# Encoder layer with a mixture of experts: the two fullest experts visited at 22 and 23, and the first weight piece split after the memory tiles

## What was changed

The ranks get other visits. Before, visits 8 and 9 have ranks 26 and 27, visits 14 and 15 have 30 and 31 (the fullest), visits 20 and 21 have 28 and 29, visits 26 and 27 have 24 and 25. After, visits 14 and 15 have 28 and 29, and visits 22 and 23 have 30 and 31; the emptier experts fill the places between in the same rising order. On ScalarE and on VectorE, the first piece of slab `xk0` is split after all four half tiles of the memory and no longer between the second and the third.

```diff
             ranks(0, 8, 1, [[1, 8]], 0)
-            for place, rank in ((10, 8), (16, 12), (22, 16), (28, 20)):
-                ranks(place, place + 4, 1, [[1, 4]], rank)
-            for place, rank in ((8, 26), (14, 30), (20, 28), (26, 24)):
+            for place, rank, end in ((10, 8, 14), (16, 12, 22), (24, 18, 26), (28, 20, 32)):
+                ranks(place, end, 1, [[1, end - place]], rank)
+            for place, rank in ((8, 26), (14, 28), (22, 30), (26, 24)):
                 ranks(place, place + 2, 1, [[1, 2]], rank)
...
-            for i in range(2):
+            for i in range(4):
                 tile_hi("memT", i, memT_hi)
-            split_hi("xk0", range(0, 1))
-            for i in range(2, 4):
-                tile_hi("memT", i, memT_hi)
-            split_hi("xk0", range(1, PIECES))
+            split_hi("xk0")
...
-            for i in range(2):
+            for i in range(4):
                 tile_lo("memT", i, memT_hi, memT_lo)
-            split_lo("xk0", range(0, 1))
-            for i in range(2, 4):
-                tile_lo("memT", i, memT_hi, memT_lo)
-            split_lo("xk0", range(1, PIECES))
+            split_lo("xk0")
```

More of the change, by code:

```diff
@@ L643, in my_jobs, with split_hi @@
                 return [i for i, job in enumerate(JOBS[name]) if EVAC[job] == "A"]
-            def split_hi(name, pieces=range(PIECES)):
+            def split_hi(name):
                 i = SLABS.index(name)
@@ L651, in split_hi @@
                     act.wait_ge(job_done, LAST[SLABS[i - 2]] + 1)
-                for c in pieces:
+                for c in range(PIECES):
                     if i == 0:
```

## What the kernel has to compute

```python
for g in range(N_GROUPS):            # 4
    for e in range(EXPERTS_PER_GROUP):   # 8
        hid = jax.nn.silu(xt @ w_gate[g, e]) * (xt @ w_up[g, e])
        y = y + ((gate[:, g, e:e + 1].astype(hid.dtype) * hid) @ w_down[g, e]).astype(jnp.float32)
```

## The kernel as it stood

| what | value |
|---|---|
| time, median of 3 | 1001.45 us (1001.41 to 1001.81) |
| profiled execution | 1000.41 us, its span 998.7 us |
| TensorE busy (PE) | 951.0 us, 95% |
| VectorE, ScalarE busy | 438.5 us, 268.7 us |
| HBM read | 248.89 MB |
| `in_w_gate`, `in_w_up`, `in_w_down` loads | 64 each, of 1024 KB |
| rows of the experts' results written by GpSimd's queue | 4.20 MB |
| second-set gate and down products | 3 of 35 (35 evictions at L1379 for 32 visits) |
| PE waits for a DMA after 470 us | 1.6 us once for `in_w_up`, 1.1 us once for `y_dram` |
| from the gather (L1776) of one visit to the next, visits 16 to 17 | 758.17 - 744.53 = 13.64 us |
| the same, visits 30 to 31 | 958.42 - 943.70 = 14.72 us |
| gather of the two visits ahead of visits 14 and 15 | 3.89 and 3.87 us (16 matmuls each), of others 2.07 us (8) |

### Its profile

One profiled execution on the slowest core, in us unless ns is written; L12 is line 12 of the kernel. 1 busy time (PEld: TensorE's weight loads), 2 busy tenths in 40 slices (PEclk: granted clock), 3 DMA queues, 4 the chain that ended last, 5 costly groups with the idle time before them and its releaser, 6 DMA issues.

```text
span 998.7 us, 16102 instructions
## 1 busy us (share of the span) xinstructions
PE 951.0 (95%) x5204; PEld 596.0 (60%) x5205; DVE 438.5 (44%) x1137; ACT 268.7 (27%) x559; POOL 72.5 (7%) x114
## 2 busy tenths in 40 slices
PE   6989999899899998999999999999999999999995
PEld 6778887567688985788444444444444444444453
DVE  3963223676558336367344333332233323333327
ACT  3433112867540233112211111111111111111110
POOL 0100000400002000022010000000000000000001
PEclk9999999999999999999999999999999999999998
DMA  9753222103212212148399999999989999999945
GB/s 343 258 163 111 85 85 93 66 19 99 86 34 105 88 32 81 50 190 336 101 373 421 420 420 421 423 421 422 389 321 425 421 424 421 422 422 422 423 183 230
DMA packets 56335, 255.91 MB, mean 256 GB/s; under 512 B 9376, under 2 KB 11424, under 8 KB 31712
## 3 DMA queue, kind: packets, MB, share of 16 engines
q1 hardware_dynamic: 50464, 248.60, 62.6%
q0 software_dynamic: 2752, 4.20, 1.2%
q10 hardware_dynamic: 3072, 2.46, 0.8%
HBM read 248.89 MB, written 11.34 MB: 261 GB/s over the span
## 4 chain that ended last, share of the span: by engine, by line
PE 83%; DVE 7%; DMA 4%; ACT 3%; issue 2%; POOL 1%; SPq 0%; DVEq 0%; POOLq 0%
PE PS L1851 22%; PE PS L1861 11%; PE PS L1461 9%; PE PS L1462 9%; PE PS L1463 9%; PE PS L1776 7%; DMA units<-in_w_up 3%; PE PS L1568 2%; PE PS L1584 2%; PE PS L1790 2%; PE PS L1902 1%; PE PS L1683 1%; PE PS L1555 1%; PE PS L1853 1%; PE PS L1671 1%
## 5 line engine op out<-in xcount | busy, mean ns | idle before, releaser
L1853 PE MATMUL PS<-units,Q 128*64 128x512 f32 x560 | 246.4, 593 | 0.0
L1851 PE MATMUL PS<-units,Q 128*64 128x512 f32 x416 | 183.2, 593 | 1.6 <-issue 1.6
L1861 PE MATMUL PS<-units,Q 128*64 128x512 f32 x280 | 126.5, 596 | 5.9 <-DVE Q L1389 5.9
L1863 PE MATMUL PS<-units,Q 128*64 128x512 f32 x280 | 127.0, 598 | 0.0
L1851 PEld LDWEIGHTS PS<-units,Q 128*64 128x64 f32 x416 | 56.5, 137 | 112.2 <-issue 112.0
L1374 DVE TENSOR_TENSOR Q<-lnB,PS 64x256 f32<-64x256 f32 x70 | 26.8, 422 | 142.6 <-ACT lnB L881 142.6
L881 ACT ACTIVATE lnB<-PS 64x256 f32<-64x256 f32 x70 | 23.1, 382 | 221.4 <-PE PS L1853 221.4
L1861 PEld LDWEIGHTS PS<-units,Q 128*64 128x64 f32 x280 | 35.7, 136 | 68.8 <-issue 66.9
L1853 PEld LDWEIGHTS PS<-units,Q 128*64 128x64 f32 x560 | 76.1, 137 | 0.0
L1461 PE MATMUL PS<-aT_hi,w_hi 128*128 128x512 f32 (+1 forms) x200 | 71.4, 357 | 0.0
L1462 PE MATMUL PS<-aT_lo,w_hi 128*128 128x512 f32 (+1 forms) x200 | 71.0, 355 | 0.0
(11 more groups left out here) (273 smaller groups left out, 1619.8 us busy)
## 6 DMA issues: line engine op xcount, KB each, us to landing
units<-in_w_up SPq DMA_DIRECT2D x64, 1024.0 KB, 17.0
units<-in_w_down SPq DMA_DIRECT2D x64, 1024.0 KB, 14.9
units<-in_w_gate SPq DMA_DIRECT2D x48, 1024.0 KB, 15.9
H<-in_w_gate SPq DMA_DIRECT2D x16, 1024.0 KB, 16.1
units<-in_w_in SPq DMA_DIRECT2D x4, 2048.0 KB, 8.3
units<-in_xkv SPq DMA_DIRECT2D x3, 2048.0 KB, 14.3
units<-in_w_out SPq DMA_DIRECT2D x2, 2048.0 KB, 7.7
units<-in_xq SPq DMA_DIRECT2D x2, 2048.0 KB, 8.2
```

What stands on the lines that cost most here:

```text
L1851: nc.tensor.matmul(PS[0:HALF, s, :], xgT(u)[:, k, slots], gate[:, k, :], start=(k == 0), stop=(k == KC - 1))
L1853: last = nc.tensor.matmul(PS[HALF:P, s, :], xgT(u)[:, k, slots], up_w(u)[:, k, :], start=(k == 0), stop=(k == KC - 1))
L1861: nc.tensor.matmul(PS[0:HALF, 5 + s, :], hidT(u)[:, k, slots], down_w(u)[:, k, 0:512], start=(k == 0), stop=(k == FC - 1))
L1863: last = nc.tensor.matmul(PS[HALF:P, 5 + s, :], hidT(u)[:, k, slots], down_w(u)[:, k, 512:1024], start=(k == 0), stop=(k == FC - 1))
```

## A guess before measuring

TensorE sets the experts' pace, only just, and waits when the weights' DMA queue falls too far behind. From 1001.45 us, plus 6.1 us of waits, minus 0.5 us at the start: 1007.0 us, range 1003.5 to 1009.5 us.

## On the chip

Run time stayed within half a per cent, up by 0.41%.

| kernel | median us | runs | ratio to before (95% interval) |
|---|---|---|---|
| before | 1001.63 | 1001.41 to 1003.49 (6) | 1 |
| after | 1006.0 | 1004.63 to 1009.75 (6) | 1.0041 (1.0026 to 1.0057) |

The change costs 4.4 us by the medians, 0.26 to 0.57% by the interval. The profiled execution of after is its longest one, 1009.75 us with a span of 1008.0 us, so the difference of the two spans would overstate the loss. Instead the visits are compared, from the gather of visit 0 to the gather of visit 31; both traces have the same work in between.

What follows compares the result with a forecast made beforehand.

Steps and rivals of the forecast that it cites:

- The waits at the end: At visits 30 and 31: the 3.9 us of waits go, as the last eight visits have a rested queue.
- The pace at which the queue falls behind: Among light pairs: DMA needs 30.4 us, TensorE 28.05 us, so the queue falls about 2.4 us further behind per pair.
- The first wait: At visit 14: the same 2.8 us wait as before visit 30, the queue having been full as long.
- The rest: Three more light pairs after visit 14, before the gathers at visits 20 and 21: 3 x 2.4 = 7.2 us of waits.
- the loss forecast for the experts: Among the experts: 10.0 us of waits against 3.9 us, a loss of 6.1 us.
- The start: At the first product, behind the last memory tile's low part: the new order lets it begin some 0.5 us earlier.
- The other side: Backlog stays under the limit up to visit 22, only 3.9 and 0.5 us go: 997.1 us; faster by over 0.2%: 0.12.

## Afterwards

### Why the prediction was right, and where two of its terms missed

**The main cause.** The change moves the two fullest experts, the full pair, from visits 14 and 15 to 22 and 23. (A third expert with more than 64 tokens stands at visit 0 in both kernels.) The pair gives TensorE 25.7 us of work beyond that of light visits, for no further weights, and is the time in which the weights' queue catches up. With it eight visits later the queue's backlog reaches its limit first, and TensorE waits 8.5 us for weights between visits 14 and 20, where it waited 3.8 us, at visits 28 to 31. That is 473.30 us from the first visit's gather to the last one's in place of 468.57 us. With the down loads of either order cut to a quarter (the down products then use what stood in the buffer), the waits are gone in both: 464.81 us with the pair at 14 and 464.78 us at 22, 997.96 and 998.02 us for the kernels. With the new places and the old start the kernel took 1007.34 us, and with the new start and the old places 1000.74 us, beside 1001.7 us for the kernel before.

**The waits at the end.** The prediction said that the 3.9 us of waits in front of visits 30 and 31 go, since the queue is rested there. They went: the last seven steps of after take 97.84 us, the pace of visits that wait for nothing.

**The pace at which the queue falls behind.** It was put at 2.4 us for a pair of visits, from 12.8 MB at 422 GB/s, 30.4 us, against 28.05 us on TensorE. After, visits 16 and 20 are 787.33 - 726.15 = 61.18 us apart, 30.6 us for a pair, 2.5 us over TensorE's own pace. This held. The Trainium skill, HBM Reference, section Specifications (TRN2), gives about 358 GB/s for a core when both of a pair stream and about 425 GB/s for one that streams alone; this kernel's 422 GB/s agrees with the second.

**The first wait.** The prediction put 2.8 us at visit 14, as many as at visit 30 before, since the queue had been full for as long. This term was too large. The first row of the timeline of after is the gather of visit 13, the second that of visit 14:

```profile
680.06 0.50 PE L1770 MATMUL PS<-h_hi,picked 128*128 128x512 f32 x1
...
695.36 0.50 PE L1770 MATMUL PS<-h_hi,picked 128*128 128x512 f32 x1
```

They are 15.30 us apart where 14.43 is the pace, so the wait in front of visit 14 is 0.9 us. It was 1.2 us with the full pair at visits 18 and 19, and 1.9 us with the new places and the old start, so it varies by about 1 us from one trace to another, but 2.8 us came in none. The rest followed at the pace forecast: from visit 14 to 20 three pairs lost 7.7 us, where 7.2 had been put. The steps add to 8.6 us of waits (8.5 us by the whole stretch) in place of 10.0, and the loss forecast for the experts, 6.1 us, is 4.7 us in the trace.

The 2.8 us from which the term was copied were not a first wait. The gathers of visits 27 to 30 before, by the timeline:

```profile
898.37 0.50 PE L1776 MATMUL PS<-h_hi,picked 128*128 128x512 f32 x1
...
912.91 0.50 PE L1776 MATMUL PS<-h_hi,picked 128*128 128x512 f32 x1
...
927.43 0.50 PE L1776 MATMUL PS<-h_hi,picked 128*128 128x512 f32 x1
...
943.63 0.50 PE L1776 MATMUL PS<-h_hi,picked 128*128 128x512 f32 x1
```

The steps are 14.54, 14.52 and 16.20 us, which is 0.1, 0.9 and 1.8 us too long, so the limit was reached at visits 28 and 29 and the 2.8 us hold more than one wait. Nor had the queue been full for as long. In windows of 5 us, the kernel before moves 334 GB/s from 740 us and 423 GB/s from 745 us on, which is 199 us ahead of the gather of visit 30. The changed kernel moves 365 GB/s from 510 us and 418 GB/s from 515 us on, 180 us ahead of the gather of visit 14. At 2.5 us for 28.05 us these 18 us are worth 1.6 us, an estimate, of the 1.9 us by which the term was too large. No run varies that length alone, so this part of the account is not shown.

**The start.** The prediction gave 0.5 us back, because the first product would begin that much earlier. It does, at 11.90 us in place of 12.44 us, and nothing of it is seen in the time: with the new start and the old places the kernel has the ratio 0.9999 to before (0.9988 to 1.0010). In the two profiled executions the gain is turned round by TensorE's clock. In the trace of before the granted clock is 0.50 from 14 to 15 us and 1.00 from 16 to 17 us, the levels 1.2 and 2.4 GHz, and the starts of the products are 0.21 us apart in the first stretch and 0.12 us in the second. The shorter step begins at 15.56 us before, but at 17.59 us after: two products of after, with their starts 0.12 us apart,

```profile
17.59 0.28 PE L1457 MATMUL PS<-memT_hi,w_lo 128*128 128x256 f32 x1
17.71 0.28 PE L1455 MATMUL PS<-memT_hi,w_hi 128*128 128x256 f32 x1
```

By 17.59 us before has begun 31 of these products and after 26, and five of them at 0.12 us are the 0.6 us by which its first result is copied later. With the old start, too, the shorter step began at 16.83, 17.20, 17.68 and 18.33 us in other runs, so the moment varies on its own. Whether the 0.5 us is there on average stays open; the runs can't tell 0.05%.

**The other side.** The way to a faster kernel was that the backlog before visit 22 stays under its limit, for 997.1 us. With lighter loads, and so with no backlog at the limit, the kernel with the pair at 22 and the old start takes 998.02 us. With the full weights the backlog does not stay under its limit.

**The sum.** 1007.0 us were forecast and 1006.0 us measured. The waits were put 1.4 us too high, and the start was credited with 0.5 us that did not arrive. The two errors partly cancel, so the nearness of the sum is in part luck; that the loss comes from waits for weights in front of the later pair is not.

### What to carry to other kernels

When the weights' queue is a little slower than the compute it feeds, every stretch with extra compute is a refill, and its place decides which waits are spared: what counts is how long the queue runs full before it and after it, in steps, until the backlog uses up the time between asking for a buffer and needing it. Here 8 us of the refill were idle with the pair at 14 and 7.4 us at 22, while the waits went from 3.8 to 8.5 us; a pair at 18 with 3.7 us was no better than one at 14. Moving the extra compute later spares waits behind its new place, and is paid for with those that build up in front of it; here the payment was larger.

### What was not expected of the hardware

The granted clock of a stretch and the pace of the products can disagree at the start. The windows view of after (stretch, us, busy us with matmuls, granted clock, DMA share, GB/s):

```profile
12.00:14.00 2.00, 2.00 (x10) 1.00 1.05 386
14.00:16.00 2.00, 2.00 (x11) 1.00 1.05 386
...
65.00:69.00 4.00, 4.00 (x13) 0.57 0.02 4
...
180.00:185.00 5.00, 3.26 (x18) 0.64 0.32 125
185.00:190.00 5.00, 5.00 (x34) 0.68 0.00 0
```

and of before:

```profile
12.00:14.00 2.00, 1.56 (x7) 0.53 1.05 387
...
65.00:69.00 4.00, 4.00 (x19) 1.00 0.01 4
...
180.00:185.00 5.00, 5.00 (x38) 0.72 0.01 5
185.00:190.00 5.00, 4.64 (x40) 1.00 0.00 0
```

From 12 to 16 us after shows 1.00 while its products are 0.21 us apart, the pace for which before shows 0.53 from 12 to 14 us and 0.50 from 14 to 15 us. Where clocks are compared at the start, the distance of equal products is the safer reading. The Trainium skill, TensorE: Matmul & The Clock Gate, section Seeing it yourself, warns that the clock's events in a trace have been unreliable; this trace agrees, by the numbers above.

The stretch from 65 to 69 us follows one in which TensorE was busy for 3.04 us of 5, in both kernels. After it, TensorE ran at 2.4 GHz in the trace of before (granted clock 1.00) and mostly at 1.2 GHz in that of after (0.57), with 13 matmuls in place of 19 in those 4 us; four traces of the experiments, with the old start and the new, show the same fall, and one with the old start does not. From 180 us on the clock is lower for 5 us before and for 10 us after, by the rows above.

The two traces that have both the fall at 65 us and the 10 us at 180, of the whole change and of the new start alone, have their first gather at 493.71 and 493.72 us. The other five have it from 489.85 to 492.56 us. That the clock's falls make this difference is likely, but no run separates them from the rest of the first 490 us. The difference is nearly as much as the loss under study, and only medians of many runs and stretches within the experts tell the two apart.
